# Head outputs of a retention layer transposed by DMAs from ScalarE in place of TensorE

### What is the reference?

```python
proj = h @ w_in
q, k, v, g, b_gate, c_gate, x_in, gate_ret, gate_conv = jnp.split(proj, SPLIT_POINTS, axis=-1)
...
o, s_new = _retention_prompt(qf, kf, vf, log_g)
o = _head_norm(o).reshape(B, L, RET_V_WIDTH).astype(h.dtype)
y_ret = (jax.nn.silu(g) * o) @ w_o_ret
...
merged = jax.nn.sigmoid(gate_ret) * y_ret + jax.nn.sigmoid(gate_conv) * y_conv
return merged @ w_out + b_out, s_new, hist_new
```

### What was edited?

In passes 1 to 7 TensorE no longer transposes the normalized head outputs. Behind the four normalizations of a head ScalarE issues four transposing DMAs, each from one 128 x 512 block of `onb` straight into its place in `gatedT`, all four counted on a new semaphore `ot_in`. VectorE waits for a head's four DMAs and multiplies `gatedT` in place with the gate, in two instructions as before. `ON` of the next head waits for the DMAs that read `onb`. The first pass and the sample tokens stay as they were.

```diff
+        ot_in = sem("ot_in")
...
+        def by_dma(P):
+
+            return P.idx in range(1, 8)
+
+        def ot_loads(P, a):
+
+            return 64 * (H * (P.idx - 1) + a + 1)
...
-                elif kind == "OT":
+                elif kind == "OT" and not by_dma(P):
                     for rb, (si, ib, t0, slot) in enumerate(P.rb):
...
                 elif kind == "ON":
                     s.wait_ge(pool_done, pool.at("rsH", p, a))
-                    if a:
+                    if by_dma(P) and (a or p > 1):
+                        s.wait_ge(ot_in, ot_loads(P, a - 1))
+                    elif a:
                         s.wait_ge(pe_done, pe.at("ot", p, a - 1, len(P.rb) - 1))
-                    elif p and not P.smp:
+                    elif by_dma(P):
                         s.wait_ge(pe_done, pe.at("ot", p - 1, 3, 3))
...
+                    if by_dma(P):
+                        for rb in range(4):
+                            s.wait_ge(act_done, act.at("onb", p, a, rb))
+                            s.dma_start_transpose(out=gatedT[:, a * 4:(a + 1) * 4, rb * 128:(rb + 1) * 128], in_=onb[:, rb, :]) \
+                                .then_inc(ot_in, 16)
...
                 elif kind == "OT":
                     v.wait_ge(act_done, act.at("sg", p, a))
+                    if by_dma(P):
+
+                        v.wait_ge(ot_in, ot_loads(P, a))
+                        for rb in (0, 2):
+                            o = gatedT[:, a * 4:(a + 1) * 4, rb * 128:rb * 128 + 256]
+                            v.tensor_tensor(out=o, in0=o, in1=sgv(P, a)[:, :, rb * 128:rb * 128 + 256], op=ALU.mult) \
+                                .then_inc(dve_done, dve.step(("gated", p, a, rb + 1)))
+                        continue
```

### Where does the old version spend its time?

The page is one execution under the profiler, slowest core; times in us unless marked ns, Lnnn a source line. Parts: engine busy times, 40 slices in busy tenths (PEclk is TensorE's granted clock), DMA queues, the critical chain, the costliest instruction groups (busy, mean ns, idle before and its releaser), DMA issues.

```text
span 3188.9 us, 51988 instructions; the slowest of 8 cores (3164.8 to 3188.9 us)
## 1 busy us (share of the span) xinstructions
PE 2994.6 (94%) x15921; PEld 1439.3 (45%) x16216; DVE 1741.0 (55%) x3464; ACT 900.1 (28%) x1532; POOL 741.5 (23%) x1072
## 2 busy tenths in 40 slices
PE   4888978799899999999999999999999999999987
PEld 2444444344354445444454445444444445444443
DVE  3455176356364665556564665556564665556365
ACT  2222133123241224312341224312341224312131
POOL 2112443411143011510133013210133011510131
PEclk9987999899999999999999999999999999999999
DMA  9997989676888354443644354443644354443533
GB/s 180 200 208 150 207 159 178 147 188 163 227 210 220 120 171 153 156 148 120 212 166 159 119 187 157 153 139 106 205 153 159 119 171 153 155 149 120 178 115 124
DMA packets 148459, 518.45 MB, mean 163 GB/s; under 512 B 18784, under 2 KB 19296, under 8 KB 147424
## 3 DMA queue, kind: packets, MB, share of 16 engines
q1 hardware_dynamic: 122736, 428.16, 40.0%
q0 software_dynamic: 23760, 86.52, 17.9%
q10 hardware_dynamic: 1696, 0.42, 0.1%
HBM read 526.64 MB, written 74.90 MB: 189 GB/s over the span
## 4 chain that ended last, share of the span: by engine, by line
PE 79%; DVE 8%; issue 4%; DMA 3%; ACT 3%; POOL 2%; SPq 0%; DVEq 0%; POOLq 0%; ACTq 0%
PE ps L949 17%; PE ps L964 9%; PE ps L894 8%; PE ps L902 7%; PE ps L917 7%; PE ps L833 6%; PE ps L810 6%; PE ps L824 6%; PE ps L910 3%; PE ps L928 3%; PE ps L860 2%; PE ps L873 1%; DVE tmp L1314 1%; DMA yp<-xa 1%; PE ps L864 1%
## 5 line engine op out<-in xcount | busy, mean ns | idle before, releaser
L949 PE MATMUL ps<-hT,ring 128*128 128x512 bf16 (+2 forms) x2890 | 564.9, 354 | 9.7 <-DVE gbuf L1147 4.1
L949 PEld LDWEIGHTS ps<-hT,ring 128*128 128x128 bf16 x2944 | 271.9, 98 | 298.6 <-issue 9.6
L1369 DVE SCALAR_TENSOR_TENSOR tmp<-ps,fwt,tmp 128x511 f32<-128x511 f32 x352 | 263.2, 748 | 219.7 <-POOL tmp L1572 167.7
L894 PE MATMUL ps<-hT,ring 128*128 128x512 bf16 (+1 forms) x1529 | 334.4, 373 | 16.7 <-ACT mergedT L1077 10.5
L964 PE MATMUL ps<-ring,gbuf 128*128 128x512 bf16 x1289 | 289.9, 382 | 6.2 <-DVE tmp L1395 2.6
L833 PE MATMUL ps<-hT,ring 128*128 128x512 bf16 (+1 forms) x1141 | 235.7, 363 | 15.4 <-DVE gbuf L1318 9.2
L894 PEld LDWEIGHTS ps<-hT,ring 128*128 128x128 bf16 x1568 | 148.4, 100 | 191.1 <-issue 37.6
L917 PE MATMUL ps<-gbuf,ring 128*128 128x512 bf16 x968 | 227.0, 384 | 6.8 <-DMA ring<-wbf 5.5
L1325 DVE TENSOR_TENSOR tmp<-tmp,ps 128x512 f32<-128x512 f32 x128 | 87.7, 686 | 261.8 <-PE ps L917 166.6
L824 PE MATMUL ps<-ring,hT 128*128 128x512 bf16 (+1 forms) x940 | 220.7, 385 | 6.4 <-DVE S_p L1284 2.0
L902 PE MATMUL ps<-hT,ring 128*128 128x512 bf16 (+1 forms) x1007 | 220.7, 372 | 5.4 <-DMA ring<-wbf 4.5
(11 more groups left out here) (204 smaller groups left out, 3856.3 us busy)
## 6 DMA issues: line engine op xcount, KB each, us to landing
ring<-wbf SPq DMA_DIRECT2D x611, 512.0 KB, 3.8
ring<-wpan POOLq DMA_DIRECT2D x109, 512.0 KB, 9.2
wbf<-ring SPq DMA_DIRECT2D x82, 512.0 KB, 7.7
xa<-xp SPq DMA_DIRECT2D x32, 512.0 KB, 6.2
xa<-wpan POOLq DMA_DIRECT2D x32, 512.0 KB, 13.7
yp<-xa SPq DMA_DIRECT2D x32, 512.0 KB, 7.0
ring<-wmod POOLq DMA_DIRECT2D x17, 512.0 KB, 16.0
wbf<-xa SPq DMA_DIRECT2D x12, 512.0 KB, 9.8
```

What stands on the lines that cost most here:

```text
L894: i = t.matmul(ps[:, 0:T], lhsT=wk[:, kc * 256 + off:kc * 256 + off + 128], rhs=h[:, kc, 0:T], start=kc == 0, stop=kc == 7)
L949: i = t.matmul(ps[:, t0:T], lhsT=wf[:, kc * 256 + off:kc * 256 + off + 128], rhs=h[:, kc, t0:T], start=kc == 0, stop=kc == 7)
L1369: v.scalar_tensor_tensor(out=y[:, o + 2 - k:o + L], in0=fa[:, o:o + L - 2 + k], scalar=fwt[:, f, k:k + 1], in1=y[:, o + 2 - k:o + L], op0= ...
```

### How fast was the old version?

| | before |
|---|---|
| time, median of 3 runs | 3230.54 us (3186.32 to 3419.77) |
| profiled execution: time, span of its slowest core | 3190.4 us, 3188.9 us |
| TensorE matmul, busy | 2994.6 us, 94% of the span |
| VectorE, busy | 1741.0 us, 55% |
| ScalarE, busy | 900.1 us, 28% |
| GpSimd, busy | 741.5 us, 23% |
| granted clock of the cores | 0.971 to 0.982 |
| DMA traffic | 518.45 MB, mean 163 GB/s |

### Did it help?

Slower: a run takes 3.9% more time than it did.

The changed kernel takes 1.0391 times as long as the kernel before (95% interval 1.0307 to 1.0475); its median is 3314.26 us (3299.45 to 3619.26, 4 runs), that of before in the same session 3208.43 us.

The account below looks back on a forecast made before the run. The prediction took TensorE as the bound: 25 us of transposes saved against 54 us of stall at head 3 gave +29 us on 3190, so 3219 us; it stated 3215 us, range 3165 to 3320 us.

Parts of the forecast that it names:

- the round trip of head 3's four transfers: Before the product reading all gated chunks: transfers take 8 us, so TensorE stands 7.7 us in each of seven passes, 54 us.
- the transposes cost it 25 us: In TensorE's chain in seven passes: removing 16 transposes a head, 0.89 us each for 28 heads, saves 25 us.
- heads 0 to 2 have enough fill: Between normalization and gating of heads 0 to 2: 5 us or more of fill should hide the DMA round trips.
- The strongest way to the other side: At head 3: four transfers need 20 us, holding back evictions and weight loads; stall near 20 us a pass, 3305 us; slower 0.36.
- The 14.5 us taken as the slowest landing: Upper bound for head 3's transfer estimate: the slowest kind of plain 512 KB load lands in 14.5 us, against 3.8 us.

### Why was the prediction wrong?

The prediction was 3215 us, no change of over 2%, in a range from 3165 to 3320 us; the kernel became 3.9% slower. The main cause of the outcome is the one that it named, the round trip of head 3's four transfers in front of the product that reads all gated chunks, at 1.6 times the size: TensorE waits 86.9 us there in seven passes, where 54 us were forecast. With head 3 alone moved to the DMAs the kernel lost 2.7%; with the tasks reordered so that some 10 us more of work lie beside the trip, that wait fell to 13.9 us.

The forecast was 29 us more, and the stages from the first head to that product grew by 136 us on the profiled core. Of the 107 us between them the stall in front of the product makes 34 (88 for 54), the slower clock behind it 16, and the rest of the heads' work 57 (32 us lost where 25 should have been saved). Step by step:

- That TensorE is the bound and the transposes cost it 25 us: right as a price: 0.89 us a head. Where a head had nothing else to pay, most of that came back, as with head 1, about 5 of 6 us in seven passes; elsewhere waits outweighed it.
- That head 3's trip takes 8 us, so that TensorE stands 7.7 us a pass, 54 us in all: the mechanism was right, and the term was too small: 12.4 us a pass. Four of seven passes waited 8.4 to 9.4 us, close to it. Three waited 12.7, 14.2 and 24.6 us; in those, beside the output store and the table load, casting loads (GpSimd's loads of panels that are not in bf16 yet) or a store of the retention state or the histories were issued. That these caused it is not shown: the last pass stored the retention state too, with no table load, and waited 8.4 us, and on another core of the same execution a pass with the output store and the table load alone waited 13.2 us. With one output store and the loads behind it held back until the gating, the wait fell to 56.7 us, so about 30 us of it were contention. The issuing had no term of its own: each transposing DMA of 128 KB holds ScalarE's queue 1.22 us, 4.9 us for four, beside a median landing of 5.8 us.
- Not in the prediction: the product after the wait ran at a mean granted clock of 0.68 in place of 1.00 where it was read, and took 5.2 us for 3.62. Over the seven passes this is 15.6 us.
- That heads 0 to 2 have enough fill, so that their trips are hidden: this step failed; it put the cost of these heads at nothing. The trips were nearly hidden, but ScalarE was not free: the copy that empties the convolution's PSUM bank stood behind the issuing. With these three heads alone on the DMAs the kernel lost 1.1%. With the same transfers issued into a buffer that nobody reads and TensorE still transposing, it lost 3.0%; in the stages of the heads all of that (84 us) lies at heads 0 and 2, where such a copy follows at once, and none at head 1.
- The strongest way to the other side, a trip near 20 us that also holds back ScalarE's evictions and the weight loads, 3305 us: the time was met, but by luck: the trip made 88 us in front of the product and not the 138 of that sum. The rest was 16 us in the product and 41 us at heads 0 and 2, less 9 us where only the transposes are gone. ScalarE's evictions were held back indeed, in other places than meant; the weight loads were not (3.8 us to landing, as before). The 14.5 us taken as the slowest landing was not the slowest: 512 KB loads issued by GpSimd took up to 21.5 us in the median.

By the Trainium skill (the page "Advanced Engine Details and Errata", section "X-Bar Transpose (TRN2)") transposing DMAs are as fast as regular ones, at an expected 350 to 400 GB/s. No run here tests that rate. The 512 KB of one head were used 7.2 us behind the first issue at head 1 (2610.42 to 2617.64, where VectorE had other work until then), so at 73 GB/s or more, and 11.7 us behind it at head 3, 45 GB/s, with issuing and landing of four transfers in it. A plain load of 512 KB, 3.8 us to landing in the median, comes to 138 GB/s by the same measure; the eight plain loads of 128 KB landed in a median of 7.8 us, no sooner than the transposing ones with 5.8 us.

Open: what sets the 1.22 us of an issue, whether another engine's queue would bear it better, and whether the copy put ahead of the issuing would free heads 0 and 2; none was tried.

### What carries over to other kernels?

Moving work from the bounding engine to the DMAs pays only where the round trip, issue time and landing together, has independent work beside it at every place; count the last use in a stage by itself, since one place a pass without such work cost more here (104 us in seven passes, with the slower clock behind it) than all 28 savings (25 us) could give back. Price the issuing on the engine that issues, and look at what stands next in its queue: a 0.6 us copy behind 4.9 us of issuing held TensorE through its PSUM bank, on an engine that was busy 28% of the time.

The Trainium skill (page "DMA: Bandwidth & Descriptors", section "Rules for kernel authors") says to issue a DMA early, compute, and wait late. With the tasks reordered so that some 10 us more work lie beside head 3's trip, the wait was 13.9 in place of 86.9 us, which agrees.

### What did the runs show of the hardware?

- A transposing DMA of a 128 x 512 bf16 block occupies ScalarE's queue for 1.19 us at the least, 1.22 us in the median and up to 10.1 us, though the profile's page doesn't count it as busy time. It moves in small pieces: 62,624 packets in the queue after against 1,696 before, for 14.7 MB more.
- Reading the gating's operand from SBUF in place of PSUM made VectorE no faster: a median of 686 ns against 682 ns for 128 x 1024 bf16.
- What the slower clock cost did not shrink with the stall. In the changed kernel, behind stalls of 8.4 to 24.6 us, the 16 matmuls of the product took 5.1 to 6.4 us, against 3.62 us at full clock. With an output store held back, behind a stall of 4.5 us, they still took 6.36 us, at a mean granted clock of 0.56. With more work beside the trip, behind a stall of 1.9 us, they took 3.61 us at 1.00.
